# Sums of squares of an output stage in float32r, from a high part and a remainder, with o loaded one head ahead of z

### Which function is being tuned?

```python
    # first block: o has shape (1, 1024 tokens, 16 heads, 128 channels)
    o = rms_norm(o, norm_w) * jax.nn.silu(z.reshape(bsz, t, nh, dh).astype(f32))
    return o.reshape(bsz, t, nh * dh).astype(h.dtype) @ w_out

def rms_norm(x, g):
    xf = x.astype(jnp.float32)
    y = xf * lax.rsqrt(jnp.mean(xf * xf, axis=-1, keepdims=True) + EPS)
    return (y * g.astype(jnp.float32)).astype(x.dtype)

    # around it
    x = x + gate[:, None, :] * y
    return rms_norm(x, final_g)
```

### Which lines change?

The squares of a head are copied on ScalarE into a float32r high part (`sq_hi`, in place of space that the last two heads fill only later), VectorE subtracts it from the squares into a float32r remainder (`sq_lo`), and TensorE adds two float32r products with ones in place of one float32 product. The square and its high part are made two heads ahead and not one. o and z get semaphores of their own; o is loaded one head ahead of z and waits for the gated product that last read its buffer. The load of x moves from the third step to the seventh.

```diff
--- before.py
+++ after.py
@@ -1114,6 +1114,8 @@
         ob = sb("ob", [P, 3, T])
         zb = sb("zb", [P, 3, T])
         sq = sb("sq3", [P, 2, T])
+        sq_hi, sq_lo = (part[:, V_HEADS - KD - 4:V_HEADS - KD - 2, :] for part in (y2_hi, y2_lo))
+        ones_r = sb("ones_r", [P, P], F32R)
         rinv = sb("rinv3", [P, T])
         nw = sb("nw", [P, 1])
         fg = sb("fg", [P, KD])
@@ -1136,8 +1138,8 @@
                 return low[:, n, :]
             return middle[:, n - KD, :] if n < KD + 2 else high[:, n - KD - 2, :]
 
-        cst = sem("c_cst"); x_in = sem("c_x"); oz_in = [sem(f"c_oz{q}") for q in range(3)]
-        sq_done = sem("c_sq"); ss_done = sem("c_ss"); ln_done = sem("c_ln"); rinv_done = sem("c_rinv")
+        cst = sem("c_cst"); x_in = sem("c_x"); o_in = [sem(f"c_o{q}") for q in range(3)]; z_in = [sem(f"c_z{q}") for q in range(3)]
+        sq_done = sem("c_sq"); sqhi_done = sem("c_sqhi"); sqlo_done = sem("c_sqlo"); ones_set = sem("c_ones"); ss_done = sem("c_ss"); ln_done = sem("c_ln"); rinv_done = sem("c_rinv")
         gz_done = sem("c_gz"); y_done = sem("c_y"); yhi_done = sem("c_yhi"); ylo_done = sem("c_ylo")
         w_in = [sem("c_w0"), sem("c_w1")]; whi_done = sem("c_whi"); wlo_done = sem("c_wlo"); w_used = sem("c_wu")
         bank_used = sem("c_bank")
@@ -1150,6 +1152,11 @@
             for dst, src in ((nw, io["norm_w"]), (fg, io["final_g"]), (np_col, io["norm_pre"])):
                 sp.dma_start(dst[:], src).then_inc(cst, 16)
 
+            def load_o(m):
+                if m >= 3:
+                    sp.wait_ge(gz_done, m - 2)
+                sp.dma_start(ob[:, m % 3, :], io["o_scr"][m]).then_inc(o_in[m % 3], 16)
+
             def load_w(m):
                 q, n = steps[m]
                 c0, cn = first_ch[q] * P, CH_PASS[q] * P
@@ -1158,13 +1165,15 @@
                 sp.dma_start(w_raw[:, m % 2, 0:cn], io["w_out"][n * P:(n + 1) * P, c0:c0 + cn]
                              ).then_inc(w_in[m % 2], 16)
 
+            load_o(0)
             for m in range(len(steps)):
                 if m < V_HEADS:
                     if m >= 3:
                         sp.wait_ge(ylo_done, m - 2)
-                    sp.dma_start(ob[:, m % 3, :], io["o_scr"][m]).then_inc(oz_in[m % 3], 16)
-                    sp.dma_start(zb[:, m % 3, :], io["z_scr"][m]).then_inc(oz_in[m % 3], 16)
-                if m == 2:
+                    sp.dma_start(zb[:, m % 3, :], io["z_scr"][m]).then_inc(z_in[m % 3], 16)
+                if m + 1 < V_HEADS:
+                    load_o(m + 1)
+                if m == 6:
                     sp.dma_start(x1[:], io["xT"]).then_inc(x_in, 16)
                 load_w(m)
             sp.wait_ge(wlo_done, len(steps))
@@ -1196,16 +1205,19 @@
 
             nc.scalar.preload_act_table_set(EXP_LN)
             def square(n):
-                act.wait_ge(oz_in[n % 3], 32 * (n // 3 + 1))
+                act.wait_ge(o_in[n % 3], 16 * (n // 3 + 1))
                 if n >= 2:
                     act.wait_ge(ss_done, n - 1)
                 nc.scalar.activation(sq[:, n % 2, :], ob[:, n % 3, :], ACT.Square).then_inc(sq_done, 1)
+                act.wait_ge(sq_done, n + 1)
+                nc.scalar.activation(sq_hi[:, n % 2, :], sq[:, n % 2, :], ACT.Copy).then_inc(sqhi_done, 1)
 
             act.wait_ge(both_set, 3)
             nc.scalar.activation(both[:], both[:], ACT.Ln).then_inc(both_set, 1)
             act.wait_ge(both_set, 4)
             nc.scalar.activation(both[:], both[:], ACT.Exp, scale=0.5).then_inc(both_set, 1)
             square(0)
+            square(1)
             for n in range(V_HEADS):
                 act.wait_ge(ss_done, n + 1)
                 if n >= 1:
@@ -1215,8 +1227,8 @@
                                          scale=1.0 / DH, bias=eps[:, 0:1]).then_inc(ln_done, 1)
                 act.wait_ge(ln_done, 2 * n + 2)
                 nc.scalar.activation(rinv[:], rinv[:], ACT.Exp, scale=-0.5).then_inc(rinv_done, 1)
-                if n + 1 < V_HEADS:
-                    square(n + 1)
+                if n + 2 < V_HEADS:
+                    square(n + 2)
                 act.wait_ge(y_done, n + 1)
                 nc.scalar.activation(y(0, n), zb[:, n % 3, :], ACT.Copy).then_inc(yhi_done, 1)
             for k in range(KD):
@@ -1249,14 +1261,16 @@
 
         def tensor(pe, next_pieces):
             def sums(n):
-                pe.wait_ge(sq_done, n + 1)
+                pe.wait_ge(sqlo_done, n + 1)
                 if n >= 1:
                     pe.wait_ge(ln_done, 2 * n)
                 for i in range(2):
-                    last = nc.tensor.matmul(p_ss[i][:], ones[:], sq[:, n % 2, i * HALF:(i + 1) * HALF],
-                                            start=True, stop=True)
+                    cut = slice(i * HALF, (i + 1) * HALF)
+                    nc.tensor.matmul(p_ss[i][:], ones_r[:], sq_hi[:, n % 2, cut], start=True, stop=False)
+                    last = nc.tensor.matmul(p_ss[i][:], ones_r[:], sq_lo[:, n % 2, cut], start=False, stop=True)
                 last.then_inc(ss_done, 1)
 
+            pe.wait_ge(ones_set, 1)
             sums(0)
             sums(1)
             def final_sums(r, part):
@@ -1349,10 +1363,19 @@
 
             def gated(n):
                 z = zb[:, n % 3, :]
-                dve.wait_ge(oz_in[n % 3], 32 * (n // 3 + 1))
+                dve.wait_ge(o_in[n % 3], 16 * (n // 3 + 1))
+                dve.wait_ge(z_in[n % 3], 16 * (n // 3 + 1))
                 nc.vector.scalar_tensor_tensor(z, ob[:, n % 3, :], nw[:, 0:1], z,
                                                ALU.mult, ALU.mult).then_inc(gz_done, 1)
 
+            def low_square(n):
+                dve.wait_ge(sqhi_done, n + 1)
+                if n >= 2:
+                    dve.wait_ge(ss_done, n - 1)
+                nc.vector.tensor_tensor(sq_lo[:, n % 2, :], sq[:, n % 2, :], sq_hi[:, n % 2, :].bitcast(F32),
+                                        ALU.subtract).then_inc(sqlo_done, 1)
+
+            nc.vector.tensor_copy(ones_r[:], ones[:]).then_inc(ones_set, 1)
             dve.wait_ge(cst, 48)
             nc.vector.tensor_tensor(fn[:], fg[:], np_col[:], ALU.mult).then_inc(fn_set, 1)
             nc.vector.memset(eps2[:], EPS * EPS).then_inc(both_set, 1)
@@ -1360,7 +1383,9 @@
             dve.wait_ge(both_set, 2)
             nc.vector.tensor_scalar_add(both[:], both[:], EPS).then_inc(both_set, 1)
             dve.wait_ge(fn_set, 1)
+            low_square(0)
             gated(0)
+            low_square(1)
             for m, (q, n) in enumerate(steps):
                 if q == 0:
                     z = zb[:, n % 3, :]
@@ -1369,6 +1394,8 @@
                     nc.vector.tensor_tensor(z, z, rinv[:], ALU.mult).then_inc(y_done, 1)
                 split(m)
                 if q == 0:
+                    if n + 2 < V_HEADS:
+                        low_square(n + 2)
                     dve.wait_ge(yhi_done, n + 1)
                     nc.vector.tensor_tensor(y(1, n), z, y(0, n).bitcast(F32), ALU.subtract).then_inc(ylo_done, 1)
                     if n + 1 < V_HEADS:
```

### What did one profiled run look like?

How to read it: one execution, slowest core, us unless ns; L and a number is a source line. 1 busy time by engine, 2 the same in 40 slices (tenths; PEclk the granted TensorE clock), 3 DMA queues, 4 the chain that set the end, 5 groups by cost and what they waited for, 6 DMA issues and landing times. The chain is left out here.

```text
span 2213.2 us, 29341 instructions
## 1 busy us (share of the span) xinstructions
PE 2054.6 (93%) x11256; PEld 1622.0 (73%) x11256; DVE 1249.4 (56%) x2389; ACT 848.4 (38%) x1361; POOL 137.2 (6%) x114
## 2 busy tenths in 40 slices
PE   5779989998999999969999999999998898999998
PEld 3567878786878778856786787777776676788777
DVE  7867867685769576727625644445453434533443
ACT  5534342534354334127502333434444444500221
POOL 0120202020111111000000000000000000000000
PEclk8989999999999999989999999999999999999999
DMA  7322323232322232337313220121202115211232
GB/s 287 138 72 69 98 66 101 62 96 62 95 67 90 71 96 65 101 119 254 116 43 128 67 71 29 65 69 38 96 29 76 58 67 209 76 48 48 76 114 77
DMA packets 127674, 199.73 MB, mean 90 GB/s; under 512 B 56324, under 2 KB 87812, under 8 KB 126384
## 3 DMA queue, kind: packets, MB, share of 16 engines
q1 hardware_dynamic: 127536, 197.86, 27.5%
HBM read 155.69 MB, written 42.11 MB: 89 GB/s over the span
## 5 line engine op out<-in xcount | busy, mean ns | idle before, releaser
L762 PE MATMUL p_job<-h_hi,w_hi 128*128 128x512 f32 x768 | 325.9, 424 | 25.2 <-DVE h_lo L194 16.7
L764 PE MATMUL p_job<-h_hi,w_lo 128*128 128x512 f32 x768 | 306.1, 399 | 0.0
L763 PE MATMUL p_job<-h_lo,w_hi 128*128 128x512 f32 x768 | 305.8, 398 | 0.0
L1612 PE MATMUL m_job<-h_hi,m_hi 128*128 128x512 f32 x576 | 250.6, 435 | 4.6 <-issue 3.9
L1614 PE MATMUL m_job<-h_hi,m_lo 128*128 128x512 f32 x576 | 228.9, 397 | 0.0
L1613 PE MATMUL m_job<-h_lo,m_hi 128*128 128x512 f32 x576 | 227.3, 395 | 0.0
L762 PEld LDWEIGHTS p_job<-h_hi,w_hi 128*128 128x128 f32 x768 | 148.1, 193 | 69.3 <-issue 24.2
L763 PEld LDWEIGHTS p_job<-h_lo,w_hi 128*128 128x128 f32 x768 | 148.5, 193 | 36.6 <-issue 8.2
L764 PEld LDWEIGHTS p_job<-h_hi,w_lo 128*128 128x128 f32 x768 | 148.1, 193 | 32.2
L1612 PEld LDWEIGHTS m_job<-h_hi,m_hi 128*128 128x128 f32 x576 | 109.8, 191 | 50.7 <-issue 31.5
L601 ACT ACTIVATE pre<-p_job 128x512 f32<-128x512 f32 x96 | 56.8, 592 | 199.9 <-PE p_job L764 199.9
(11 more groups left out here) (393 smaller groups left out, 4229.0 us busy)
## 6 DMA issues: line engine op xcount, KB each, us to landing
w_raw<-in_w SPq DMA_DIRECT2D x49, 512.0 KB, 3.7
m_raw<-in_w SPq DMA_DIRECT2D x49, 512.0 KB, 3.8
rows<-grows SPq DMA_DIRECT2D x32, 512.0 KB, 6.5
ada<-in_ada_w SPq DMA_DIRECT2D x8, 1024.0 KB, 5.4
z_scr<-pre SPq DMA_DIRECT2D x16, 512.0 KB, 2.6
o_scr<-oT SPq DMA_DIRECT2D x64, 128.0 KB, 1.8
ob<-o_scr SPq DMA_DIRECT2D x16, 512.0 KB, 3.9
zb<-z_scr SPq DMA_DIRECT2D x16, 512.0 KB, 4.8
```

Source lines behind the costliest of these rows:

```text
L762: nc.tensor.matmul(bank, hi, h_hi[:, k, cut], start=(k == 0), stop=False)
L763: nc.tensor.matmul(bank, hi, h_lo[:, k, cut], start=False, stop=False)
L764: last = nc.tensor.matmul(bank, lo, h_hi[:, k, cut], start=False, stop=(k == KD - 1))
L1612: nc.tensor.matmul(bank, hi, h_hi[:, k, cut], start=(k == 0), stop=False)
```

### What were the times without the change?

| what | before |
|---|---|
| time, median of 3 runs (lowest to highest) | 2211.53 us (2211.33 to 2214.33) |
| the profiled execution | 2215.01 us, span 2213.2 us |
| TensorE busy (PE), mean granted clock | 2054.6 us (93%), 0.974 |
| VectorE busy (DVE) | 1249.4 us (56%) |
| ScalarE busy (ACT) | 848.4 us (38%) |
| first pass of the output stage, all of its sums of squares | 988.8 to 1080.3 us of the span |
| median of one float32 piece of these sums (128x128 by 128x512), two for each half of a head | 592 ns, x64 |

### What did the forecast say?

TensorE was taken to bound the first pass before the change, VectorE after it. A gain of 4 to 5.5 us against one stall of 3 to 5 us gave about -1 us: 2210 us, range 2204 to 2216.5.

### What happened to the run time?

New time over old: 1.0023, so close to no change.

| what | before | after |
|---|---|---|
| median of 20 runs each (lowest to highest) | 2211.43 us (2207.14 to 2223.09) | 2218.11 us (2213.36 to 2222.45) |
| ratio to before, 95% interval | | 1.0023 (1.0014 to 1.0032) |
| the profiled execution | 2215.01 us | 2218.14 us |
| first remainder of the first pass to the last one (start to start) | 88.75 us | 94.08 us |
| rin_col written, near the end of the output stage | 1236.5 us | 1242.6 us |

The ratio compares all runs; the two medians alone give 1.0030, which lies in its interval. The change made the kernel slower, by about a quarter of a per cent, and the first pass is where: of the 6.1 us by which the stage ends later, 5.3 lie between the first and the last remainder.

What follows compares the result with a forecast made beforehand.

Steps and rivals of the forecast that it cites:

- Cheaper sums would free about 0.8 us of TensorE a head, but VectorE would become the limit at 5.6 to 5.7 us: First pass of the output stage: TensorE's share of a head falls from 5.86 to about 5.05 us; VectorE then limits.
- 4 to 5.5 us of gain would be left: First pass: 3 to 4 us saved with VectorE as the limit, plus about 1.5 us at the ends of the pass.
- The ends: Ends of the first pass: last two heads without new subtract, first without gap, together about 1.5 us more gain.
- x would make one wait of 3 to 5 us: Middle of the first pass: the 4 MB load of x, ahead of o and z in their queue, stalls it once, 3 to 5 us.
- After the wait the pass would go on as before it: First pass after the stall behind x: nothing catches up the lost time, and no further loss was counted.
- The start of the pass would only gain: Start of the first pass: the first head has no gap, part of about 1.5 us gained at the ends; no loss counted.

### Why was the prediction wrong: the load of x cost 8.4 us, not 3 to 5?

The prediction summed a gain of 4 to 5.5 us and one wait of 3 to 5 us for transfers behind x to about -1 us, and gave 2210 us (2204 to 2216.5). Measured were 2218.11 us, slower than before by a ratio of 1.0023 (1.0014 to 1.0032).

**The main cause is the place of the 4 MB load of x.** The change moved it from the third step of the output stage into the middle of its first pass. The o of the ninth head, the next o behind x in the same queue, landed 13.3 us after its issue; ScalarE wanted it after 5.1 us and waited 8.12 us, and the high part, the remainder and the products of the seventh head stood behind that wait. With x alone put back at the third step the changed kernel took 2208.62 us, 0.9976 of before (0.9965 to 0.9986). With x alone moved in the kernel before, and nothing else changed, it took 2220.56 us, 1.0034 of before (1.0021 to 1.0046); both ratios are to runs of the kernel before made beside them, with a median of 2213.91 us. From the start of the first head's remainder on VectorE to that of the last one's (the pass here; an interval is from one such start to the next) the parts nearly add up: the change without the move makes it 2.9 us shorter (85.84 against 88.75), the move alone 7.7 us longer (96.41), both together 5.3 us longer (94.08).

Point by point:

- *Cheaper sums would free about 0.8 us of TensorE a head, but VectorE would become the limit at 5.6 to 5.7 us.* Right. Four float32r pieces start 0.23 us apart where four float32 pieces filled 1.88 us; a plain head, which no load or late sum holds up, went from 5.85 to 5.59 us with no idle time between VectorE's instructions. With the new subtract left out (and x at the third step) a plain head took 5.23 us, so it was VectorE that limited it. The working had a slip without effect: 1.88 us less 0.9 is 0.98, not 0.8, but the 1.88 hold the tail of the last piece. Pieces of 592 ns that fill 1.88 us start 0.43 us apart, four take about 1.7, and 0.8 is what is saved.
- *4 to 5.5 us of gain would be left.* Right in size, and in part by luck: 1.2 us in the first interval, 2.3 in nine plain ones and 1.7 in the last two, 5.2 us together. The ends gave 2.9 us where about 1.5 were forecast, and 14 heads at 5.6 to 5.7 us would give 2.2 to 3.6 us against 5.86, not the 3 to 4 of the forecast.
- *x would make one wait of 3 to 5 us.* The mechanism was right, and this term was mis-sized: the wait was 8.12 us. I took x alone at 409 GB/s, about 10 us, less the 5.6 us after which o is wanted. In 1019.6 to 1035.1 us all transfers together ran at 375 GB/s, which is 5.8 MB, and only 4.19 of them were x's, so x landed 15.5 us after its issue. But o is issued 5.2 us after x, which I didn't count either; x had 10.3 us left then, and the 10 were right by luck. What was left out in the end is that o needs time behind x: it landed 3 us later, and it was wanted after 5.1 us and not 5.6. 10.3 + 3.0 - 5.1 makes 8.2 us. The interval from one remainder to the next grew to 13.45 us, 7.6 above the 5.85 of before.
- *After the wait the pass would go on as before it.* The sum had nothing for the restart, which cost 0.8 us. TensorE had been idle for 8.2 us and came back at the lower clock, with products 0.43 us apart for its first microseconds; the sums it made for a coming head were late, and the second interval after the long one took 6.64 us, 0.8 more than before. The Trainium skill, page TensorE: Matmul & The Clock Gate, Part 1, gives 426.7 and 215.7 ns from start to start for matmuls of 512 columns at its two clocks, 1.2 and 2.4 GHz; the trace agrees with 0.43 us and, 5% above the page, 0.227 us.
- *The start of the pass would only gain.* Missed. Before, the long float32 sums of the second head kept TensorE working until its first products; the granted clock was 1.00 from 1000 us on. The short float32r sums end at 995.5 us, TensorE is idle for 3.42 us until 998.95, and the products run at a granted clock of 0.50 until past 1004 us. The sums of the third head come late, ScalarE's Ln waits 2.98 us for them, and that interval takes 7.96 us: 2.1 us lost. With x back at the third step and eight matmuls that compute nothing put in the gap, the products started 0.23 us apart almost at once, which shows that the idle time kept the clock low. What it is worth in time isn't shown: that kernel then waited 3.77 us for an o behind x and took 2210.27 us, no less than the 2208.62 us without the eight matmuls. Nor is the size fixed: in the kernel with x at the third step alone the same 3.42 us of idle time came first, the products were faster again from 1001.6 us, and the Ln waited 1.76 us for its sums and not 2.98.

The pass by these terms, the gain, x (7.6 and 0.8) and the low clock at the start: -5.2 + 8.4 + 2.1 = +5.3 us, which is what it grew by. Against the forecast of about -1 us, x cost some 4 us more and the low clock at the start 2 us that weren't in the sum; the gain was there. The first remainder starts 0.7 us later as well (997.67 against 997.00, and a stage start 0.1 us earlier), and the stage ends 6.1 us later.

How x slows o was at first seen too simply, as the order within a queue alone. In the changed kernel that order is what holds o: in 1025 to 1032 us its queue moved 94 packets with 3.08 MB, 33 KB each, which are rows of x and no others. But with x in ScalarE's queue the o issued 0.5 us ahead of it still landed after 15.0 us, together with x, and the kernel took 2218.64 us. With x there in eight loads of 4 KB rows that o landed after 5.7 us (the time was 2215.22 us, as ScalarE's eight issues held up its own stream). Two queues thus take turns: while o waited, 104 packets of x moved 3.41 MB and 85 of the other queue 0.22 MB; with rows of 4 KB, 295 packets moved 1.07 MB and 259 moved 1.00 MB. The Trainium skill, page DMA: Bandwidth & Descriptors, section Queues, rings and completion order, says that a DMA engine goes round between the queues packet by packet; the trace agrees, with these near equal counts, and its packets of x were as long as its rows.

Loading o a head ahead of z didn't make up for squaring it two heads ahead: an o was issued 7.9 us before its square could start in the kernel before (1034.31 to 1042.22 us), and 5.1 us in the kernel after (1024.85 to about 1029.97, 0.96 us behind the start of the Exp before it). The median o landed 4.5 us after its issue, so that is enough; with 4 MB in front it isn't. The longer lead didn't suffice either: with x alone moved in the kernel before, the square waited 6.1 us, there for the z behind that o, which landed 13.7 us after its issue.

### What carries over to other kernels?

Before a large load is moved into a steady loop, set its bytes, plus all that the loop loads meanwhile, against the measured rate, and compare with how far ahead of its use the loop issues its own loads; a loop whose limiting engine is full gives none of that wait back. A second queue didn't protect small loads from a large one with long rows (15.0 us to landing). When work moves from the limiting engine to two others, write down the new busy time of all three first: here 0.8 us a head became 0.27. Look also at what the engine that gets less work does ahead of its next dense stretch: here it stood idle for 3.42 us, and the interval after that was 2.1 us longer.

### What did the runs show of the hardware that was not expected?

- A 512 KB load in rows of 4 KB, issued 0.5 us ahead of a 4 MB load in rows of 32 KB on another queue, landed with it (15.0 us); against the same bytes in eight loads with rows of 4 KB, issued over 5.27 us, it took 5.7 us. The two queues moved nearly as many packets in both cases (104 to 85, 295 to 259), so bytes went by the length of the rows.
- Eight DMA issues in a row on ScalarE took 5.27 us, and ScalarE's next instruction waited 4.26 us for them; one took 0.38 us and held up nothing.
- Making TensorE's work ahead of a stretch shorter made the stretch slower: with 3.4 us of idle time in place of float32 sums it began at a granted clock of 0.50, where it had been 0.89.
